# Attention products with V stationary, and heads that leave TensorE feature by token

## The chip, the cores and the metric

The kernel runs on all 8 NeuronCores of one Trainium2 chip as eight independent programs; nothing is exchanged between them. The metric is the device time of the slowest core in microseconds. Before the change it is 552.84 us, the median of 3 runs (552.25 to 553.66). Its engines are named as the profile names them: PE (TensorE matmuls), PEld (its loads of the stationary operand), DVE (VectorE), ACT (ScalarE), POOL (GpSimd) and SP (SyncE, which issues the DMAs).

## What is computed

A decoder trunk of two layers on 1024 tokens with 1024 features, in float32. Core c owns the 128 queries of block c; the keys are all tokens up to its own block, padded in front. Only the attention of layer 0 and its output projection matter here.

```python
# (A) sparse attention, 8 heads, one shared K and V of 64 features
p = jax.nn.softmax(logits, axis=-1)            # chosen keys only
ya = jnp.einsum('bhqk,bqkd->bqhd', p, v_sel)
# (B) stick-breaking attention, 8 heads, each with its own K and V
a = jnp.where(strict, jnp.exp(jax.nn.log_sigmoid(z) + after), 0.0)
yb = jnp.einsum('bhqs,bshd->bqhd', a, v)
y = jnp.concatenate([ya, yb], -1) @ w_out_even[i]
h = h + rms_norm(y, g[1])
f = swiglu(rms_norm(h, g[2]), w_ffn_in[layer], w_ffn_out[layer])
h = h + rms_norm(f, g[3])
```

Layer 1 has a gated spatial mixing in place of the attention, and then a SwiGLU of its own.

## The kernel before, in words

**Precision.** Each float32 operand is split into a bf16 high part and a bf16 low part, and a product is three bf16 matmuls: high by high, high by low, low by high. Weights come from HBM in groups of 128x2048 float32 (1 MB) through a ring of stage buffers. `split_hi` (L291, ACT; L287 for two groups on POOL) makes the high part of a group, `split_lo` (L297, DVE or POOL) the low part, and SP loads a stage again once the low part of its earlier group is made (`load`, L276).

**Order.** The order of work on each engine is written out by hand, and semaphores tie the engines together. On an engine nothing passes an instruction that waits. `his(act, end)` and `los(dve, end)` issue all splits up to a group at the place where they stand.

**Attention.** For each of the 8 stick-breaking heads (n = 0 to 7) and then the 8 sparse heads (n = 8 to 15), the attention weights [128 queries, 1024 keys] are turned by TensorE, four 128x128 blocks at a time (`turn`, L697), copied to bf16 by ACT (`copy_turned`, L989) and completed with a low part by DVE (`lo_turned`, L1281). Then `pv(n)` (L718 to L720) multiplies with V in 8 key tiles of 3 matmuls. The turned attention weights (128 keys x 128 queries) are stationary, and V (128 keys x 64 features) is moving, so a head comes out as queries by 64 features. All stick-breaking heads fill bank 7; a sparse head lands in bank 6 or 7.

In the stick-breaking part PE also makes the keys (`kb_half`, L337 to L339) and the logits z (L670); DVE does a clamp, a scan and a subtraction per head (L1264, L1273, L1274), and ACT an exponential and a logarithm. In the sparse part one iteration of the loop at L783 holds on PE `logits(h+2)` (L736), two `turn` halves and `pv(h+7)`; on DVE `mask(h+2)` (L1314), two `lo_turned` and `invert(h)`, which makes the reciprocal sum of the softmax (L1321); on ACT two `copy_turned`, `raise_p(h+2)` (L1019) and `scale(h-2)` (L1026), which writes a finished sparse head into `o_cat`, multiplied per query by its reciprocal.

**After the heads.** `o_cat` (queries by 1024 features) has to become features by queries for the output projection. For each quarter of its features `feat_hi` (ACT, L1031) and `feat_lo` (DVE, L1327) split it, `turn_feat` (PE, L777) turns four 128x128 blocks, and `feat_copy` (ACT, L1035) brings them to `featT`. The quarters of the stick-breaking heads go first. The last head's product stands after the first two turned quarters. Then `out_rows(0, ...)` projects in 4 weight groups of 12 matmuls (L330 to L332), and `boundary(0)` follows: squares, a reciprocal root on DVE, and the split and turn of the next input.

Around this point ACT issues the splits of groups 15 to 17, waits for the last turned quarter, and issues group 18; DVE issues the low parts of groups 15 to 18 in one run, and then the first instruction of the boundary (L1361).

## Time and profile before

| | before |
|---|---|
| median of 3 runs | 552.84 us |
| the profiled execution | 546.82 us |
| span of its slowest core (core 7) | 545.1 us |
| spans of the 8 cores | 535.9 to 545.1 us |
| mean granted clock of core 7 | 0.939 |
| PE busy | 480.9 us (88%) |
| DVE busy | 450.8 us (83%) |
| ACT busy | 334.4 us (61%) |
| chain that ended last | PE 45%, DVE 33%, DMA 9%, ACT 7% |

A busy share is an average over stages with different limits, so the stages are read one by one. A matmul's recorded duration holds its way through the array too: what a matmul costs in a dense row of them is the distance from one start to the next, the pitch. The granted clock has two levels here, 1.2 and 2.4 GHz, shown as 0.5 and 1.00. A float32 matmul that is no transpose is listed as two records.

### The profile page before, as it was taken

The numbers are of one execution on the slowest core, as the hardware profiler recorded it, in microseconds if no ns is written. First come the engines' busy times: TensorE is split into PE (matmuls) and PEld (weight loads), VectorE is DVE, ScalarE is ACT, GpSimd is POOL, SyncE is SP. The second block draws the span as 40 slices with busy tenths as digits, with TensorE's granted clock in tenths as the row PEclk, the third lists the DMA queues.
The fourth block names the chain that finished last, engine by engine and source line by source line (L and its number), as shares of the span: only waits on it lengthen the run. The fifth ranks groups of instructions, "written<-read, shape, count | busy, mean of one in ns | idle before, by whom it ended". The sixth has DMA issues, their size and how long they took to land.

```text
span 545.1 us, 7404 instructions; the slowest of 8 cores (535.9 to 545.1 us)
## 1 busy us (share of the span) xinstructions
PE 480.9 (88%) x2900; PEld 249.1 (46%) x2900; DVE 450.8 (83%) x573; ACT 334.4 (61%) x354; POOL 115.0 (21%) x69
## 2 busy tenths in 40 slices
PE   5969999998999779979699998598986888999994
PEld 2534555843454456644244443343453453444441
DVE  3973999648779899688859987789999979999994
ACT  5842444353634759854658765577767566887951
POOL 5700496580330349203000000000004000000000
PEclk9965999999599979999799999989999989999999
DMA  8999154010202204895599999967979999899941
GB/s 237 333 280 314 28 215 159 1 55 34 78 0 78 77 13 176 287 320 213 135 321 337 332 334 334 355 221 280 312 295 325 343 363 311 272 319 338 350 179 38
DMA packets 19794, 122.53 MB, mean 225 GB/s; under 512 B 2480, under 2 KB 3632, under 8 KB 6320
## 3 DMA queue, kind: packets, MB, share of 16 engines
q1 hardware_dynamic: 19616, 122.06, 66.8%
q8 instruction: 23, 0.38, 0.3%
q14 instruction: 11, 0.09, 0.1%
q10 hardware_dynamic: 144, 0.00, 0.0%
HBM read 120.88 MB, written 0.52 MB: 223 GB/s over the span
## 4 chain that ended last, share of the span: by engine, by line
PE 45%; DVE 33%; DMA 9%; ACT 7%; issue 5%; POOL 0%; SPq 0%; ACTq 0%; DVEq 0%; POOLq 0%
DVE w_lo L297 17%; DMA w_stage<-weights 6%; PE ps L330 6%; PE ps L331 5%; PE ps L332 5%; ACT w_hi L291 4%; PE ps L557 3%; PE ps L589 3%; PE ps L593 3%; PE ps L591 3%; PE ps L697 2%; DVE cum L1273 2%; PE ps L670 2%; PE ps L337 2%; PE ps L338 2%
## 5 line engine op out<-in xcount | busy, mean ns | idle before, releaser
L297 DVE TENSOR_TENSOR w_lo<-w_stage,w_hi 128x2048 bf16<-128x2048 f32 (+1 forms) x91 | 206.7, 2304 | 21.2 <-ACT w_hi L291 21.0
L291 ACT ACTIVATE w_hi<-w_stage 128x2048 bf16<-128x2048 f32 (+1 forms) x101 | 188.0, 1893 | 20.7 <-DMA w_stage<-weights 20.6
L330 PE MATMUL ps<-w_hi,featT 128*128 128x512 bf16 x256 | 100.0, 391 | 4.2 <-DVE w_lo L297 2.5
L331 PE MATMUL ps<-w_lo,featT 128*128 128x512 bf16 x256 | 99.6, 389 | 0.0
L332 PE MATMUL ps<-w_hi,featT 128*128 128x512 bf16 x256 | 99.4, 388 | 0.0
L297 POOL TENSOR_TENSOR w_lo<-w_stage,w_hi 128x2048 bf16<-128x2048 f32 x12 | 49.0, 4082 | 31.3 <-ACT w_hi L291 31.0
L529 POOL TENSOR_TENSOR gains<-gain,gain 128x1024 f32<-128x1024 f32 x3 | 7.1, 2361 | 182.8 <-DVE lo_tok L1466 157.2
L330 PEld LDWEIGHTS ps<-w_hi,featT 128*128 128x128 bf16 x256 | 25.6, 100 | 35.4 <-issue 4.6
L1213 DVE TENSOR_SCALAR_CACHE_REDUCE junk<-score,small 128x1024 bf16<-128x1024 f32 x31 | 39.6, 1278 | 1.0
L332 PEld LDWEIGHTS ps<-w_hi,featT 128*128 128x128 bf16 x256 | 25.6, 100 | 32.1 <-issue 3.3
L331 PEld LDWEIGHTS ps<-w_lo,featT 128*128 128x128 bf16 x256 | 25.6, 100 | 27.2 <-issue 1.7
L330 PE MATMUL ps<-w_hi,ffT 128*128 128x512 bf16 x88 | 33.5, 380 | 2.4 <-DVE w_lo L297 2.0
L338 PE MATMUL ps<-xa,w_hi 128*128 128x128 bf16 (+1 forms) x128 | 35.5, 303 | 0.0
L337 PE MATMUL ps<-xa,w_hi 128*128 128x128 bf16 (+1 forms) x128 | 35.5, 303 | 0.0
L339 PE MATMUL ps<-xa,w_lo 128*128 128x128 bf16 (+1 forms) x128 | 35.4, 302 | 0.0
L331 PE MATMUL ps<-w_lo,ffT 128*128 128x512 bf16 x88 | 33.4, 379 | 0.0
L332 PE MATMUL ps<-w_hi,ffT 128*128 128x512 bf16 x88 | 33.4, 379 | 0.0
L989 ACT ACTIVATE aT<-ps 128x512 bf16<-128x512 f32 x32 | 18.5, 594 | 14.7 <-PE ps L697 14.7
L1281 DVE TENSOR_TENSOR aT<-ps,aT 128x512 bf16<-128x512 f32 x32 | 21.2, 685 | 7.6 <-ACT aT L989 7.4
L1099 ACT ACTIVATE sg<-ps,small 128x256 f32<-128x256 f32 x22 | 10.4, 473 | 27.0 <-PE ps L332 22.4
L589 PE MATMUL ps<-w_hi,xa 128*128 128x512 bf16 x64 | 25.1, 393 | 0.0
L591 PE MATMUL ps<-w_lo,xa 128*128 128x512 bf16 x64 | 25.0, 391 | 0.0
(196 smaller groups left out, 886.6 us busy)
## 6 DMA issues: line engine op xcount, KB each, us to landing
w_stage<-weights SPq DMA_DIRECT2D x102, 1024.0 KB, 9.9
xT<-xT SPq DMA_DIRECT2D x8, 512.0 KB, 9.9
gain<-gains SPq DMA_DIRECT2D x7, 512.0 KB, 12.0
w_idx<-w_idx SPq DMA_DIRECT2D x8, 194.0 KB, 9.3
sw<-spatial_w SPq DMA_DIRECT2D x1, 1024.0 KB, 10.4
v_gain<-v_rows SPq DMA_DIRECT2D x1, 1024.0 KB, 12.1
v_bias<-v_rows SPq DMA_DIRECT2D x1, 1024.0 KB, 14.3
vis<-hidden SPq DMA_DIRECT2D x1, 512.0 KB, 19.6
```

The lines of the kernel that those rows point to most:

```text
L291: eng.activation(hi, src, ACT.Copy).then_inc(self.hi_done, 1)
L297: eng.tensor_tensor(self.w_lo[SLOT_OF[g]][:, a:b], self.stage[STAGE_OF[g]][:, a:b], self.w_hi[SLOT_OF[g]][:, a:b], ALU.subtract).then_inc( ...
L330: pe.matmul(out, x_hi, hi, start=first, stop=False)
L331: pe.matmul(out, x_hi, lo, start=False, stop=False)
L332: return pe.matmul(out, x_lo, hi, start=False, stop=last)
L337: pe.matmul(out, hi, x_hi, start=first, stop=False)
L338: pe.matmul(out, hi, x_lo, start=False, stop=False)
L339: return pe.matmul(out, lo, x_hi, start=False, stop=last)
L589: pe.matmul(out, x_hi, hi, start=first, stop=False)
L591: pe.matmul(out, x_hi, lo, start=False, stop=False)
L1213: link(dve, dve.tensor_scalar(self.junk16[:, :], self.score[:, :], self.thr_f, None, ALU.is_ge, ALU.add, accum_out=self.count))
L1281: dve.tensor_tensor(self.aT[n % 2][:, 1, half], self.ps[:, turn_bank(n, c), :], self.aT[n % 2][:, 0, half], ALU.subtract).then_inc(self.aT ...
```

## The change

V becomes the stationary operand (128 keys x 64 features) and the turned attention weights the moving one (128 keys x 128 queries). A head comes out as 64 features by 128 queries; the two heads of a pair fill partitions 0 to 63 and 64 to 127 of one bank. Nothing has to be turned any more, so the four quarter turns, their splits and copies go; ACT and DVE write the high and low parts straight into `featT`. The softmax's reciprocals now vary along the free dimension: for each pair `spread` makes two float32 matmuls whose stationary operand is the reciprocal column broadcast to 64 columns and whose moving operand is the identity. ACT copies the result to `r_a`, DVE multiplies the pair's heads with it into `o_a`, ACT makes its high part and DVE its low part. The last head's product and the last `spread` move behind the first weight group of the output projection.

```diff
-        self.o_cat = at("o_cat", [P, D], F32, 217)
+        self.o_a = at("o_a", [P, PAIRS, P], F32, 217)
+        self.r_a = at("r_a", [P, PAIRS, P], F32, 219)
...
-                    out = self.ps[:, 7, h * HD:(h + 1) * HD] if n < HEADS else self.ps[:, 6 + h % 2, 0:HD]
-                    if n == HEADS + 1:
-                        pe.wait_ge(q["ob_copied"], 1)
-                    elif n > HEADS + 1:
-                        pe.wait_ge(q["scaled"], h - 1)
+                    rows, pair = slice(HD * (h % 2), HD * (h % 2 + 1)), h // 2
+                    out = self.ps[rows, 7, pair * P:(pair + 1) * P] if n < HEADS else self.ps[rows, 6 + pair % 2, 0:P]
+                    if n == HEADS + 2:
+                        pe.wait_ge(q["ob_lo"], 1)
+                    elif n > HEADS + 2:
+                        pe.wait_ge(q["scaled"], pair - 1)
                     for j in range(NT):
                         a_hi, a_lo = (self.aT[n % 2][:, i, j * P:(j + 1) * P] for i in range(2))
                         v_hi, v_lo = ((v[:, j, h * HD:(h + 1) * HD] for v in self.vb) if n < HEADS else
                                       (v[:, j, :] for v in self.va))
-                        pe.matmul(out, a_hi, v_hi, start=j == 0, stop=False)
-                        pe.matmul(out, a_hi, v_lo, start=False, stop=False)
-                        ins = pe.matmul(out, a_lo, v_hi, start=False, stop=j == NT - 1)
+                        pe.matmul(out, v_hi, a_hi, start=j == 0, stop=False)
+                        pe.matmul(out, v_lo, a_hi, start=False, stop=False)
+                        ins = pe.matmul(out, v_hi, a_lo, start=False, stop=j == NT - 1)
                     ins.then_inc(q["pv_done"], 1)
...
+                def spread(pair):
+
+                    bank, at = (0, 0) if pair == PAIRS - 1 else (6 + pair % 2, P)
+                    for e in range(2):
+                        pe.wait_ge(q["inverted"], 2 * pair + e + 1)
+                        ins = pe.matmul(self.ps[HD * e:HD * (e + 1), bank, at:at + P],
+                                        self.cell(3, 2 * pair + e).to_broadcast([P, HD]), self.ident[:, :],
+                                        start=True, stop=True)
+                    ins.then_inc(q["spread"], 1)
...
-                turn_feat(0, 0)
-                turn_feat(0, 1)
-                pv(2 * HEADS - 1)
+                    if h and h % 2 == 0:
+                        spread(h // 2 - 1)
...
+                def head_chunk(k):
+
+                    pair = k % PAIRS
+                    if k == 0:
+                        pe.wait_ge(q["ob_lo"], 1)
+                    elif k >= PAIRS:
+                        pe.wait_ge(q["oa_lo"], pair + 1)
+                    part = self.featT[:, (2 if k < PAIRS else 0) + pair // 2, :, :]
+                    return part[:, pair % 2, :], part[:, 2 + pair % 2, :]
+
+                def last_head(i):
+
+                    if i == 1:
+                        spread(PAIRS - 1)
+                        pv(2 * HEADS - 1)
...
-                turn_feat(0, 2)
-                out_rows(0, G_WO, 4, lambda k: feat_chunk(0, k, FEAT_ORDER[0]),
-                         lambda i: turn_feat(0, 3) if i == 2 else None)
+                out_rows(0, G_WO, 4, head_chunk, last_head)
...
-                def scale(h):
-
-                    act.wait_ge(q["pv_done"], HEADS + h + 1)
-                    act.wait_ge(q["inverted"], h + 1)
-                    act.activation(self.o_cat[:, h * HD:(h + 1) * HD], self.ps[:, 6 + h % 2, 0:HD], ACT.Copy,
-                                   scale=self.cell(3, h)).then_inc(q["scaled"], 1)
+                def spread_copy(pair):
+
+                    act.wait_ge(q["spread"], pair + 1)
+                    bank, at = (0, 0) if pair == PAIRS - 1 else (6 + pair % 2, P)
+                    act.activation(self.r_a[:, pair, :], self.ps[:, bank, at:at + P], ACT.Copy
+                                   ).then_inc(q["spread_copied"], 1)
+
+                def oa_hi(pair):
+
+                    act.wait_ge(q["scaled"], pair + 1)
+                    act.activation(self.featT[:, pair // 2, pair % 2, :], self.o_a[:, pair, :], ACT.Copy
+                                   ).then_inc(q["oa_hi"], 1)
...
-                    if h >= 2:
-                        scale(h - 2)
                     if h == 1:
                         act.wait_ge(q["pv_done"], HEADS)
-                        act.activation(self.o_cat[:, HALF:D], self.ps[:, 7, :], ACT.Copy).then_inc(q["ob_copied"], 1)
-                        act.wait_ge(q["ob_copied"], 1)
-                        feat_hi(0, 2, self.o_cat)
-                        feat_hi(0, 3, self.o_cat)
-                    if h == 6:
-                        act.wait_ge(q["scaled"], 4)
-                        feat_hi(0, 0, self.o_cat)
-                scale(HEADS - 2)
-                feat_copy(0, 0)
-                scale(HEADS - 1)
-                feat_copy(0, 1)
+                        act.activation(self.featT[:, 2:4, 0:2, :], self.ps[:, 7, :].rearrange("p (a b n) -> p a b n", a=2, b=2),
+                                       ACT.Copy).then_inc(q["ob_hi"], 1)
+                    if h in (3, 5, 7):
+                        spread_copy(h // 2 - 1)
+                    if h in (5, 7):
+                        oa_hi(h // 2 - 2)
+                self.his(act, G_WO + 1 + AHEAD)
+                spread_copy(PAIRS - 1)
+                oa_hi(PAIRS - 2)
+                oa_hi(PAIRS - 1)
...
-                act.wait_ge(q["scaled"], HEADS)
-                feat_hi(0, 1, self.o_cat)
-                feat_copy(0, 2)
-                self.his(act, G_WO + 1 + AHEAD)
-                feat_copy(0, 3)
...
+                def oa_scale(pair):
+
+                    dve.wait_ge(q["spread_copied"], pair + 1)
+                    dve.wait_ge(q["pv_done"], HEADS + 2 * pair + 2)
+                    bank = self.ps[:, 6 + pair % 2, :]
+                    dve.tensor_tensor(self.o_a[:, pair, :], bank[:, 0:P], self.r_a[:, pair, :], ALU.mult
+                                      ).then_inc(q["scaled"], 1)
+
+                def oa_lo(pair):
+
+                    dve.wait_ge(q["oa_hi"], pair + 1)
+                    part = self.featT[:, pair // 2, :, :]
+                    dve.tensor_tensor(part[:, 2 + pair % 2, :], self.o_a[:, pair, :], part[:, pair % 2, :], ALU.subtract
+                                      ).then_inc(q["oa_lo"], 1)
...
-                    if h == HEADS - 2:
-                        feat_lo(0, 0, self.o_cat)
-                        feat_lo(0, 1, self.o_cat)
-                    if h == HEADS - 1:
-                        feat_lo(0, 2, self.o_cat)
+                    if h == 2:
+                        dve.wait_ge(q["ob_hi"], 1)
+                        dve.tensor_tensor(self.featT[:, 2:4, 2:4, :], self.ps[:, 7, :].rearrange("p (a b n) -> p a b n", a=2, b=2),
+                                          self.featT[:, 2:4, 0:2, :], ALU.subtract).then_inc(q["ob_lo"], 1)
+                    if h in (3, 5, 7):
+                        oa_scale(h // 2 - 1)
+                    if h == 7:
+                        oa_lo(0)
...
-                feat_lo(0, 3, self.o_cat)
+                oa_lo(1)
+                self.los(dve, G_WO + 1 + AHEAD)
+                oa_lo(2)
+                oa_scale(PAIRS - 1)
+                oa_lo(PAIRS - 1)
```

`turn_feat`, `feat_copy` and `feat_lo` stay for the later boundaries, with their counts shifted.

## Rows read from the trace of the kernel before

**Rows 1.** Busy time by stretch: PE, PEld, DVE, ACT, POOL, PEclk, DMA share, GB/s.
```profile
160.00:200.00 40.00, 32.17 (x242) 18.11 (x241) 36.03 (x33) 22.61 (x26) 10.52 (x11) 0.94 0.15 53
200.00:225.00 25.00, 23.47 (x346) 18.08 (x345) 21.18 (x50) 22.47 (x49) 18.93 (x7) 0.97 0.56 181
300.00:320.00 20.00, 20.00 (x109) 9.70 (x108) 19.50 (x19) 15.39 (x13) 0.00 (x0) 1.00 1.00 330
```

**Rows 2.** Timeline of PE, one iteration of the sparse heads: start, duration, instruction.
```profile
211.62 0.19 PE L718 MATMUL ps<-va_hi,aT 128*128 128x64 bf16 x1
...
212.31 1.03 PE L736 MATMUL ps<-ka,q_split_even 128*128 128x512 bf16 x4
213.18 1.15 PE L697 MATMUL ps<-ident,soft 128*128 128x128 f32 x8
214.16 0.19 PE L718 MATMUL ps<-va_hi,aT 128*128 128x64 bf16 x1
```

**Rows 3.** Timeline of DVE in the same iteration.
```profile
212.28 1.28 DVE L1281 TENSOR_TENSOR aT<-ps,aT 128x512 bf16<-128x512 f32 x2
...
214.86 1.28 DVE L1281 TENSOR_TENSOR aT<-ps,aT 128x512 bf16<-128x512 f32 x2
```

**Rows 4.** Busy time by stretch, as in rows 1, ahead of the SwiGLU.
```profile
255.00:260.00 5.00, 5.00 (x25) 2.25 (x23) 4.16 (x7) 1.79 (x3) 2.94 (x2) 1.00 0.00 0
```

**Rows 5.** Timeline of PE, a row of 128-column bf16 matmuls, first and 45th.
```profile
107.83 0.22 PE L337 MATMUL ps<-xa,w_hi 128*128 128x128 bf16 x1
...
110.28 0.22 PE L339 MATMUL ps<-xa,w_lo 128*128 128x128 bf16 x1
```

**Rows 6.** Line 718: loads of the turned weights as stationary operand, ns min/median/max.
```profile
L718 PEld LDWEIGHTS ps<-va_hi,aT x64: 96/98/98, 205.8 to 223.9; 128*128 128x128 bf16 x64
```

**Rows 7.** Timeline of PE in the stick-breaking part, around the first two products.
```profile
146.93 0.26 PE L718 MATMUL ps<-vb_hi,aT 128*128 128x64 bf16 x1
...
148.23 0.61 PE L337 MATMUL ps<-xa,w_hi 128*128 128x512 bf16 x1
...
161.24 0.19 PE L720 MATMUL ps<-vb_hi,aT 128*128 128x64 bf16 x1
161.37 1.98 PE L670 MATMUL ps<-kb,qb 64*128 64x512 f32 x4
```

**Rows 8.** Timeline of DVE: instructions that waited, time and releaser in brackets.
```profile
160.41 0.69 DVE L1258 TENSOR_TENSOR kb<-ps,row 128x512 f32<-128x512 f32 x1 [1.02 <-PE ps L339]
...
186.45 1.22 DVE L1264 SCALAR_TENSOR_TENSOR soft<-soft,ps 128x1024 f32<-128x1024 f32 x1 [0.38 <-ACT soft L977]
...
202.64 1.22 DVE L1314 CUSTOM_DVE_ANT_0 cum<-ps,mask 128x1024 f32<-128x1024 f32 x1 [0.62 <-PE ps L736]
```

**Rows 9.** Timeline of PE from head 6's product to the output projection.
```profile
200.18 0.26 PE L718 MATMUL ps<-vb_hi,aT 128*128 128x64 bf16 x1
...
201.48 1.12 PE L736 MATMUL ps<-ka,q_split_even 128*128 128x512 bf16 x4
...
222.13 0.19 PE L720 MATMUL ps<-va_hi,aT 128*128 128x64 bf16 x1
...
224.27 0.38 PE L330 MATMUL ps<-w_hi,featT 128*128 128x512 bf16 x1
```

**Rows 10.** Timeline of PE, 14 float32 matmuls (28 records) of 128 columns.
```profile
234.86 3.29 PE L863 MATMUL ps<-ident,ones 128*128 128x128 f32 x28
```

**Rows 11.** Timelines of ACT and DVE from the last head to the boundary.
```profile
225.72 5.52 ACT L291 ACTIVATE w_hi<-w_stage 128x2048 bf16<-128x2048 f32 x3
...
225.39 0.43 DVE L1327 TENSOR_TENSOR lo_tok<-o_cat,hi_tok 128x256 bf16<-128x256 f32 x1 [2.01 <-ACT hi_tok L1031]
227.68 8.90 DVE L297 TENSOR_TENSOR w_lo<-w_stage,w_hi 128x2048 bf16<-128x2048 f32 x4 [1.86 <-ACT w_hi L291]
236.49 0.68 DVE L1361 TENSOR_TENSOR ygg<-ps,gains 128x512 f32<-128x512 f32 x1
```

**Rows 12.** Line 938 of the kernel: ACT copies of 128 columns, ns min/median/max.
```profile
L938 ACT ACTIVATE qi<-ps x2: 270/276/281, 28.7 to 28.8; 128x128 f32<-128x128 f32 x2
```

More of the change, by code:

```diff
@@ L240, in __init__ @@
                  "relu_done scored v_ready v_copied v_hi v_lo va_copied va_hi va_lo ka_hi ka_lo ka_ready qa_hi qa_lo q_stacked q_copied kb_ready kb_copied "
-                 "z_ready raised_soft soft_done soft_masked sub_done a_done a_masked pv_done logits_ready masked raised inverted ob_copied "
-                 "scaled feat_hi feat_lo feat_turned feat_copied y_first y_squared gains_ready h_done h_squared rstd_ready hg_done "
+                 "z_ready raised_soft soft_done soft_masked sub_done a_done a_masked pv_done logits_ready masked raised inverted ob_hi ob_lo "
+                 "spread spread_copied scaled oa_hi oa_lo feat_hi feat_lo feat_turned feat_copied y_first y_squared gains_ready h_done h_squared rstd_ready hg_done "
                  "gated mult_done f_hi f_lo f_turned fT_copied gelu_done "
@@ L380, in program @@
         MIX_BANK = (6, 7, 4, 5)
-        FEAT_ORDER = ((2, 3, 0, 1),) + ((0, 1, 2, 3),) * 3
         def turn_bank(n, c):
@@ L809, in out_rows, with feat_chunk @@
                         ins.then_inc(used, 1)
-                def feat_chunk(s, k, order):
+                def feat_chunk(s, k):
                     if k % 2 == 0:
-                        pe.wait_ge(q["feat_copied"], QUARTERS * s + k // 2 + 1)
-                    part = self.featT[:, order[k // 2], :, :]
+                        pe.wait_ge(q["feat_copied"], QUARTERS * (s - 1) + k // 2 + 1)
+                    part = self.featT[:, k // 2, :, :]
                     return part[:, k % 2, :], part[:, 2 + k % 2, :]
+                def head_chunk(k):
[10 more added lines that the diff above has]
+                        pv(2 * HEADS - 1)
                 def in_block(g0, n, s, bank):
@@ L825, in in_block @@
                                 turn_feat(s, i)
-                        hi, lo = feat_chunk(s, k, FEAT_ORDER[s])
+                        hi, lo = feat_chunk(s, k)
                         ins = self.mm_tokens(pe, self.ps[:, bank, :], hi, lo, g, k % 4 * BANK, BANK, k == 0, k == KD - 1)
```

26 lines of the change are left out of this document (11 added, 15 removed).

## The prediction

> **What bounds the kernel now.** I read three views in this order. The busy time by stretch says which engine is full in the stage that the change touches: from 200 to 225 us PE is busy 23.47 of 25 us, DVE 21.18 and ACT 22.47, while from 160 to 200 us DVE leads (36.03 of 40) and PE has 32.17 [rows 1]. No engine has room for a large addition in the sparse heads. The timeline of one iteration of the sparse heads gives the sizes. On PE the product with V takes 212.31 - 211.62 = 0.69 us for 24 matmuls (0.029 us each), the logits 0.87 and the two turns 0.98, in all 2.54 us [rows 2]. DVE starts its turned parts every 214.86 - 212.28 = 2.58 us [rows 3]. So PE and DVE run side by side at the same pace, and what is added to either sets the pace by itself. Third, the chain of waits and the stretches behind the attention say whether a delay reaches the end. From 255 to 260 us the DMA engines are idle (share 0.00) [rows 4]: all stage buffers are full and wait for splits that stand behind the boundary. From 300 to 320 us they are full (1.00, 330 GB/s) [rows 1]. The load stream is started again by the splits after the boundary, so a later boundary moves it by the same amount, and nothing is fetched ahead meanwhile. I take a delay of the boundary as passed on in full.
>
> **The sum.** It is made against the profiled execution: span 545.1 us, time 546.82, which lies 6.0 us under the median of the runs shown (552.84). The difference is added to the median.
>
> (1) The product. The number of matmuls stays 24 per head, but 128 columns move in place of 64. A dense row of bf16 matmuls with 128 moving columns goes from 107.83 to 110.28 in 44 steps, 0.0557 us each [rows 5]. One product then takes 24 x 0.0557 = 1.34 us in place of 0.69: +0.65 us, on 16 heads 10.4 us of PE time. What is new is a stationary operand of 64 columns. No row has that shape. From below, it can't be faster than its moving columns (0.0557, or 0.053 at 2.4 GHz for 128 columns). From above I take a load that isn't hidden: half of the 98 ns that a 128-column load shows [rows 6], so 0.105 us. I take 0.0557, since in every dense row the load is hidden behind the columns.
>
> (2) What of it lies on the path in the stick-breaking part. Where DVE leads, a longer product is hidden; where DVE waits for PE or for ACT behind PE, it isn't. Head 0's product (146.93 to 148.23, 1.30 us at the 1.2 GHz level) stands ahead of the key products at whose end DVE waits 1.02 us for PE [rows 7, 8]. It grows by 1.3 us at that level; if the clock comes back at the same time as now, half of it is returned by columns that then run fast: 0.65. Heads 1 and 2 lie under DVE's scan and `choose`: 0. Head 3's product delays z(6), behind which DVE waits 0.38 us for ACT [rows 8]: 0.65. Heads 4 and 5 are hidden but for some 0.05. Head 6 starts at 200.18 and logits(2) at 201.48 at the low level, and DVE waits 0.62 for that logits [rows 8, 9]: between 0.65 and 1.3, I take 0.85. Together 2.2 us at the start of logits(2).
>
> (3) The sparse loop, from logits(2) at 201.48 to the end of head 14's product at 222.13 + 0.03 = 222.16: 20.7 us now [rows 9]. After the change PE needs 0.87 + 0.98 + 1.34 = 3.19 us in each of 6 iterations and 0.98 + 1.34 = 2.32 in the last two (no logits), with 0.1 for the slow start: 23.9 us. That is +3.2. The small waits of PE that lie in the 20.7 are used up. DVE needs 2.58 us plus one of `oa_scale` or `ob_lo` (below 0.7), so it stays just inside 3.19; in iteration 6, where PE has no logits, I add 0.3 for a turn that waits for DVE. DVE's `oa_scale` waits for ACT's `spread_copy`, which stands behind `raise_p`; queued behind that wait is `mask(h+2)`, some 0.4 us late, which the next turn but one still makes in time.
>
> (4) `spread` in iterations 2, 4 and 6: two float32 matmuls of 128 columns. Fourteen such take 3.29 us, 0.235 each [rows 10], so 0.47 per pair, 3 x 0.47 = 1.4 us on PE's path. The fourth stands behind the first weight group.
>
> (5) The change of shape. In front of the z matmuls, which use 64 of the array's rows, the start comes 0.13 us after the last product's matmul, 0.10 more than its pitch of 0.029 [rows 7]. Entering a 64-column shape may cost the same, or nothing. Some ten products on the path: 0 to 1.3 us, I take 1.0.
>
> So the end of head 14's product moves by 2.2 + 3.2 + 0.3 + 1.4 + 1.0 = 8.1 us.
>
> (6) The tail. Now ACT starts the split of group 15 at 225.72, 3.56 us after head 14's product, DVE runs four low parts from 227.68 to 236.49, and the boundary's first instruction follows at once: 14.3 us after that product [rows 9, 11]. The 16 quarter turns, 4 `feat_hi`, 4 `feat_copy` and 8 `scale` leave. After the change ACT has copied the last turned half while PE is in head 14's product, does `spread_copy(2)` and `oa_hi(1)` (about 0.28 each, as the 128-column copies [rows 12]) and starts group 15 right at that product's end, E. DVE makes the low parts of 15, 16, 17 from E + 1.95 at 2.2 each, to E + 8.6. Then come `oa_lo(2)` and `oa_scale(3)` (128 columns, 0.15 to 0.43, at most the 256-column one [rows 11], say 0.45 for both), ACT's `oa_hi(3)` 0.35, `oa_lo(3)` 0.2; only now may ACT split group 18 (1.85), and DVE follows with its low part (2.2): the boundary starts at E + 13.6. PE starts the projection at E, with the fourth `spread` and the last product (1.8) behind its first group: three groups of 2.6 end at E + 9.6, which is when `oa_lo(3)` comes, so PE waits little. The tail is thus 0.7 us shorter (14.3 - 13.6). What hides the last product here is the run of splits on DVE; SP's loads behind groups 15 to 17 are released some 3 us later than now, which is hidden, as the DMA hole shows [rows 4].
>
> The sum: 8.1 - 0.7 = +7.4 us. I take 0.2 off for holes of PE that fill and so keep the clock up: +7.2. The profiled execution would be at 554.0, and the median at 560.0 us.
>
> The Trainium skill bears on (1). "TensorE: Matmul & The Clock Gate", section "Weight-path perf modes", says that the fast load of the stationary operand needs a full 128 columns of a type other than fp32, and "TensorEngine Tiling (Array Packing)", section "Feature Incompatibilities", that column tiling excludes it. By the first page's "LDWEIGHTS" section, a plain load of 64 columns is an estimated 53 ns; if hidden, the sum stays as above. The same page's sustained figure of about 81 ns per load and matmul at 128 columns would make a product 1.94 us, the mild end of rival (a); the dense row disagrees with it for a full stationary operand, at 0.0557 us [rows 5].
>
> **The rivals.**
> (a) The narrow stationary operand is not hidden. With a pitch between 0.08 us (half way) and 0.105 us a product is 1.9 to 2.5 us, 0.6 to 1.2 more than I took, on some 11 products: +7 to +13 on top, a median of 567 to 573. For it: no row has the shape. Against it: the 98 ns loads vanish behind even 64 moving columns.
> (b) Faster than before: PE's added columns are covered and the tail decides. In the sparse loop ACT and DVE would have to be what paces it, so that PE's 0.65 fits into waits; then only (4)'s remainder is paid, and the projection's early start (now 2.1 us after head 14, then 0) with ACT's start of the splits 3.56 us earlier [rows 9, 11] gives up to 3 us: a median near 550. It decides if PE's pitch with 64 stationary columns is below 0.035 us. Against it: PE's 2.54 of 2.58 us [rows 2, 3].
> (c) The delay is there but partly returned behind the boundary. Splits that stand ready and DMA slack would give back 3 to 5 us: a median of 555 to 557. For it: groups 15 to 17 free their stages only 3 us later. Against it: the idle DMA [rows 4].
> (d) The product costs more and the tail does not shorten, as DVE's longer detour over ACT meets waits that I have not seen: +2 to +4, 562 to 564.
>
> **How the numbers follow.** The forecast with (d)'s lower half has 0.58, (a) 0.14, (b) 0.05, (c) 0.15, (d)'s rest 0.08. The range reaches down over (c) and up into the mild end of (a): 555 to 567.5. About 0.3% of the time, 1.7 us, is what a measurement of this kernel can tell from no change. Slower by over that has (forecast, a, c, d) 0.92, less 0.01 that a (c) gives nearly all back; faster 0.05, the same 0.04.
>
> **What would show each step.** In the changed profile: products at 0.056 us pitch and 1.34 us each; iterations of the sparse loop 3.2 us long with PE free of waits and DVE waiting for logits; `spread` at about 0.47 us; group 15's split right behind head 14's product; one wait of ACT's group 18 split ahead of the boundary; the boundary's first instruction at about 243.7 on core 7; the DMA hole before the SwiGLU as long as now. A pitch over 0.07, PE waits inside the loop, or a boundary to end distance that shrinks by more than 1 us would each make the prediction wrong.

## The result, and the profile after

The changed kernel takes 557.15 us (median of 8 runs, 554.71 to 559.79) against 552.21 us (median of 8 runs on the same chip): a ratio of 1.0086, 95% interval 1.0061 to 1.0111, so +4.9 us where +7.2 was forecast; the time lies in the range given, 555 to 567.5 us. On a second chip the same pair gave 1.0092 (1.0056 to 1.0128). The profiled execution took 558.58 us, its slowest core (core 4) 556.9. Four later kernels ran on a chip that was too uneven for close ratios; they are used for their traces.

The page of the changed kernel (core 4), its busy times and its chain:

```profile
PE 493.4 (89%) x2854; PEld 261.9 (47%) x2900; DVE 452.9 (81%) x578; ACT 329.2 (59%) x346; POOL 113.2 (20%) x69
...
PE 59%; DVE 23%; DMA 7%; ACT 6%; issue 4%; POOL 0%; SPq 0%; ACTq 0%; DVEq 0%; POOLq 0%
```

PE has 12.5 us more and the chain now runs 59% of the span over PE, 45% before. By stretch, core 7 (columns as in rows 1), in the heads:

```profile
160.00:200.00 40.00, 34.30 (x234) 20.88 (x234) 33.52 (x34) 21.33 (x27) 10.79 (x11) 0.91 0.13 50
200.00:225.00 25.00, 25.00 (x287) 20.11 (x287) 20.04 (x46) 17.89 (x36) 18.07 (x7) 1.00 0.75 235
```

From 200 to 225 us PE is busy without a hole (23.47 of 25 before, [rows 1]), while DVE falls from 21.18 to 20.04. PE now sets the pace of the sparse heads. The timeline of PE shows two iterations, one with a `spread` and one without:

```profile
206.57 1.04 PE L747 MATMUL ps<-ka,q_split_even 128*128 128x512 bf16 x4
207.44 1.04 PE L697 MATMUL ps<-ident,cum 128*128 128x128 f32 x8
208.41 0.24 PE L719 MATMUL ps<-aT,va_hi 128*64 128x128 bf16 x1
208.49 0.22 PE L720 MATMUL ps<-aT,va_lo 128*64 128x128 bf16 x1
...
209.55 0.32 PE L729 MATMUL ps<-ident,small 128*64 128x128 f32 x1
...
209.72 0.22 PE L721 MATMUL ps<-aT,va_hi 128*64 128x128 bf16 x1
...
210.09 1.04 PE L747 MATMUL ps<-ka,q_split_odd 128*128 128x512 bf16 x4
...
213.39 1.04 PE L747 MATMUL ps<-ka,q_split_even 128*128 128x512 bf16 x4
```

From logits to logits it is 213.39 - 210.09 = 3.30 us without `spread` and 210.09 - 206.57 = 3.52 with it, against 2.55 before in the iteration of [rows 2], from 212.31 to 214.86. The product's 24 starts lie between 208.41 and 209.72: 22 of the 23 steps, from 208.49, take 1.23 us, 0.0559 each. DVE, in the same stretch, now waits for the logits:

```profile
207.64 1.23 DVE L1333 CUSTOM_DVE_ANT_0 soft<-ps,mask 128x1024 f32<-128x1024 f32 x1 [0.61 <-PE ps L747]
...
211.16 1.23 DVE L1333 CUSTOM_DVE_ANT_0 soft<-ps,mask 128x1024 f32<-128x1024 f32 x1 [0.24 <-PE ps L747]
```

Line 719 as a group, the load of V as the stationary operand (answers to rows 6), and two rows of PE where a product begins (answers to rows 7):

```profile
L719 PEld LDWEIGHTS ps<-aT,va_hi x64: 106/110/110, 205.1 to 229.6; 128*64 128x64 bf16 x64
```

```profile
156.77 0.24 PE L719 MATMUL ps<-aT,vb_hi 128*64 128x128 bf16 x1
156.85 0.22 PE L720 MATMUL ps<-aT,vb_lo 128*64 128x128 bf16 x1
```

The load is recorded at 110 ns, longer than the 98 of 128 columns [rows 6], and yet costs nothing at a pitch of 56 ns. The first step of a product is 0.08 us, 0.024 over the pitch.

The tail of core 7, ACT and then DVE (start, duration, instruction, wait in brackets):

```profile
225.01 5.52 ACT L292 ACTIVATE w_hi<-w_stage 128x2048 bf16<-128x2048 f32 x3
...
234.09 0.31 ACT L1053 ACTIVATE featT<-o_a 128x128 bf16<-128x128 f32 x1 [3.20 <-DVE o_a L1347]
234.31 1.90 ACT L292 ACTIVATE w_hi<-w_stage 128x2048 bf16<-128x2048 f32 x1
```

```profile
226.96 6.70 DVE L298 TENSOR_TENSOR w_lo<-w_stage,w_hi 128x2048 bf16<-128x2048 f32 x3 [0.71 <-ACT w_hi L292]
...
236.24 2.29 DVE L298 TENSOR_TENSOR w_lo<-w_stage,w_hi 128x2048 bf16<-128x2048 f32 x1 [1.51 <-ACT w_hi L292]
238.45 0.68 DVE L1397 TENSOR_TENSOR ygg<-ps,gains 128x512 f32<-128x512 f32 x1
```

Head 14's product ends at 225.37 (last start 225.31), the boundary begins 13.1 us later (14.3 before, [rows 9, 11]). ACT's split of group 18 stands behind a wait of 3.20 us for DVE, and DVE then waits 1.51 us for it.

**Stretches over all eight cores.** The table gives medians in us, read from the starts of four instructions in each core's timeline: first z matmul, first projection matmul, first instruction of the first boundary, and that of the fourth. (On a few cores, the late ones of the changed kernel among them, the record of the first projection matmul is missing and a later one is read, some 0.4 us on; that moves no median.) The last column is for late cores: those whose first z matmul starts after 121.5 us (the median core is at 119 to 121). They are the ones that tend to end last.

| kernel | z to projection | projection to boundary | z to boundary | boundary to 4th | late cores, z to boundary |
|---|---|---|---|---|---|
| before, first profile | 100.4 | 12.2 | 112.8 | 300.7 | 114.8, 114.9 |
| before, again | 99.9 | 12.2 | 113.0 | 299.8 | 114.8 |
| changed, first profile | 106.4 | 13.0 | 120.1 | 305.1 | 120.1, 120.2 |
| changed, second chip | 105.7 | 13.0 | 118.7 | 299.8 | |
| before, columns doubled | 105.3 | 12.2 | 117.5 | 300.5 | |
| changed, half the columns | 100.0 | 14.5 | 114.5 | 299.6 | 115.4 |
| alternating halves | 99.6 | 14.8 | 114.7 | 300.6 | 116.1 |
| the same, select late | 100.5 | 13.6 | 113.9 | 300.0 | four of 114.3 |
| `spread` twice | 107.2 | 13.0 | 120.7 | 299.9 | 120.7, 120.7 |
| pairs, second chip | 101.5 | 12.5 | 113.9 | 299.5 | 115.3, 115.9 |

On the late cores, among which the forecast's core 7 was, the change costs 120.1 - 114.8 = 5.3 us; on the median core 5.7 (118.7 - 113.0) to 7.3 (120.1 - 112.8). The time of the slowest core, +4.9 and +5.0, is near the former.

The runs also give the span of every core in every execution, which shows more than the slowest core alone. Over the executions that the ratios are taken from, against the kernel before on the same chip:

| kernel | mean core span | slowest core |
|---|---|---|
| changed, second chip | +6.0 | +5.3 |
| before, columns doubled | +4.1 | +1.9 |
| changed, half the columns | +1.7 | +1.7 |
| alternating halves | +1.1 | -0.1 |
| the same, select late | +1.9 | +2.0 |
| pairs, second chip | +1.5 | +1.4 |

All are in us. The 95% interval of a mean is some 0.8 us to either side, that of a slowest core some 1.5.

### The profile page after: what moved, and what is told of

It reads as the page before. It is cut to its first block, busy times and chain, and to the rows that moved or that the text cites. A ratio compares the mean times of both kernels' runs of the same rounds, so it can differ in the third digit from the quotient of the medians.

```text
span 556.9 us, 7346 instructions; the slowest of 8 cores (549.2 to 556.9 us)
## 1 busy us (share of the span) xinstructions
PE 493.4 (89%) x2854; PEld 261.9 (47%) x2900; DVE 452.9 (81%) x578; ACT 329.2 (59%) x346; POOL 113.2 (20%) x69
## 4 chain that ended last, share of the span: by engine, by line
PE 59%; DVE 23%; DMA 7%; ACT 6%; issue 4%; POOL 0%; SPq 0%; ACTq 0%; DVEq 0%; POOLq 0%
DVE w_lo L298 11%; PE ps L333 10%; PE ps L331 9%; PE ps L332 9%; ACT w_hi L292 4%; DMA w_stage<-weights 4%; PE ps L557 3%; PE ps L697 2%; PE ps L593 2%; PE ps L591 2%; PE ps L589 2%; PE ps L670 2%; DMA kaki<-kika 2%; DVE cum L1292 2%; PE ps L340 2%
## 5 line engine op out<-in xcount | busy, mean ns | idle before, releaser
L333 PE MATMUL ps<-w_hi,featT 128*128 128x512 bf16 x254 | 102.5, 404 | 0.5
L332 PE MATMUL ps<-w_lo,featT 128*128 128x512 bf16 x247 | 99.6, 403 | 3.1 <-issue 2.0
L331 PE MATMUL ps<-w_hi,featT 128*128 128x512 bf16 x247 | 99.4, 402 | 2.0 <-DVE w_lo L298 1.5
L331 PEld LDWEIGHTS ps<-w_hi,featT 128*128 128x128 bf16 x256 | 26.2, 102 | 36.1 <-issue 12.6
L333 PEld LDWEIGHTS ps<-w_hi,featT 128*128 128x128 bf16 x256 | 26.2, 102 | 34.2 <-issue 12.3
L332 PEld LDWEIGHTS ps<-w_lo,featT 128*128 128x128 bf16 x256 | 26.3, 103 | 29.5 <-issue 10.4
L339 PE MATMUL ps<-xa,w_hi 128*128 128x128 bf16 (+1 forms) x126 | 34.4, 299 | 0.7 <-issue 0.7
L338 PE MATMUL ps<-xa,w_hi 128*128 128x128 bf16 (+1 forms) x124 | 33.5, 296 | 0.0
L1123 ACT ACTIVATE sg<-ps,small 128x256 f32<-128x256 f32 x22 | 10.4, 471 | 32.1 <-PE ps L333 27.5
L557 PE MATMUL ps<-xT,w_idx 128*128 128x512 f32 x32 | 18.1, 693 | 7.7 <-DMA xT<-xT 7.7
L593 PE MATMUL ps<-w_hi,xa 128*128 128x512 bf16 x62 | 23.8, 384 | 0.0
```

The costliest lines, as they stand in the source:

```text
L331: pe.matmul(out, x_hi, hi, start=first, stop=False)
L332: pe.matmul(out, x_hi, lo, start=False, stop=False)
L333: return pe.matmul(out, x_lo, hi, start=False, stop=last)
L338: pe.matmul(out, hi, x_hi, start=first, stop=False)
L339: pe.matmul(out, hi, x_lo, start=False, stop=False)
L557: pe.matmul(self.ps[:, c, :], self.w_idx[:, k, 0:P], self.xT[:, k, c * HALF:(c + 1) * HALF], start=k == 0, stop=k == KD - 1)
```

## The experiments

**The kernel before, unchanged.** 

> The kernel before, unchanged, profiled once more beside the other experiments. In the first two profiles the changed kernel is 6.6 us longer from the first z to the first boundary, and 4.4 us longer from there to the last boundary, where both run the same code. Theory: the second part is not the change but the granted clock of the last SwiGLU (0.81 to 0.93 in places, where the first profile of before has 1.00), so this profile will show the distance between first and last boundary anywhere from 300 to 306 us, and the distance from the first z to the first boundary again at 112.7 +- 1 us. Rival: the later part belongs to the change; then this profile shows 300.7 +- 1 us again and a clock of 1.00 there.

548.84 us beside a median of 548.19 on its chip. It is the base of the next three. z to boundary is 113.0 us, as expected, and its late core has the 114.8 us of the first profile. The 299.8 us from the first to the fourth boundary fit the theory as well as its rival, so this run alone does not say to what the 4.4 us belong; that is taken up under "Passing on".

**Only the columns.** V stays moving, but 128 of its columns in place of 64 (the neighbour head's, or the next key tile's where V is shared, a line that the cut leaves out), so that the outputs are not the reference's.

```diff
-out = self.ps[:, 7, h * HD:(h + 1) * HD] ...
+out = self.ps[:, 7, h // 2 * P:(h // 2 + 1) * P] ...
-v_hi, v_lo = ((v[:, j, h * HD:(h + 1) * HD] for v in self.vb) ...
+v_hi, v_lo = ((v[:, j, h // 2 * P:(h // 2 + 1) * P] for v in self.vb) ...
```

> The kernel before with the V operand of each product twice as wide: the turned weights stay stationary, and 128 columns move in place of 64 (the neighbour head's V, or the next key tile's), so the outputs of the attention heads are not the reference's. Everything else is as before. Theory (PE's columns are the cost): a product takes 1.34 us, and the first boundary comes 5 to 6 us later; the kernel is 1.009 to 1.011 of before. Rival 1 (the cost is in the new shape, the spreads or the detour over ACT): within 0.3% of before. Rival 2 (PE has room in the sparse loop): the boundary moves by under 2 us.

A product of it on PE, first and last row:

```profile
207.28 0.22 PE L719 MATMUL ps<-va_hi,aT 128*128 128x128 bf16 x1
...
208.56 0.22 PE L721 MATMUL ps<-va_hi,aT 128*128 128x128 bf16 x1
```

The same 0.0557 us with a full stationary operand. z to projection is 105.3 us, +5.4 over its base, where the change has +5.8 to +6.0: the added columns alone make nearly the whole loss of the heads. The boundary comes 4.5 us later (117.5), less than the 5 to 6 expected, and the ratio of 1.0035 (0.9997 to 1.0073) misses the expected 1.009 to 1.011. The mean core's +4.1 us agrees with the trace; the slowest core has only +1.9. In this profile every core starts its first z before 121 us and has 117.0 to 117.9 us from there to the boundary, so the last core reaches it at 237.3, no later than the late core before (237.9). Why the cores lie closer together here is not shown.

**Everything but the columns.** The changed kernel with 64 of its 128 queries in the products.

```diff
+a_hi, a_lo, half = a_hi[:, 0:HD], a_lo[:, 0:HD], out[:, 0:HD]
-pe.matmul(out, v_hi, a_hi, start=j == 0, stop=False)
+pe.matmul(half, v_hi, a_hi, start=j == 0, stop=False)
```

> The changed kernel with the moving operand of each product cut to 64 of the 128 queries; half of each head's results is left out, so the output is not the reference's. The 64-column stationary operand, the spreads and the new tail stay. Theory (columns are the cost, a 64-column load hides behind even 64 moving columns): pitch 0.029 to 0.032 us, a product 0.7 us, first z to first boundary 5 us shorter than in the changed kernel (some 114 us), time within 0.3% of before. Rival (a narrow stationary operand loads slowly, near 0.053 us, which 128 columns just cover): pitch stays at 0.05 or more, and the time stays within 0.2% of the changed kernel (1.007 to 1.010 of before).

```profile
207.55 0.22 PE L720 MATMUL ps<-aT,va_hi 128*64 128x64 bf16 x1
...
208.30 0.20 PE L722 MATMUL ps<-aT,va_hi 128*64 128x64 bf16 x1
```

23 steps take 0.75 us, 0.033 each, near the 0.029 of a full stationary operand: even with 64 moving columns the load, recorded at 113 ns here, is hidden but for some 0.004 us, so rival (a) is out. The heads are as short as before (100.0 us), but the ratio is 1.0037 (1.0001 to 1.0073), a little over the expected 0.3%: the tail takes 14.5 us from the projection on. That was new and is taken up below.

**Two products side by side.** Even key blocks go to output partitions 0 to 63 and odd ones to 64 to 127, by turns; the two partial sums are not added, so the outputs are not the reference's.

```diff
+for j in range(0, NT, 2):
+    for step in range(3):
+        for e in range(2):
+            ins = pe.matmul(outs[e], (v_hi, v_lo, v_hi)[step], (a_hi, a_hi, a_lo)[step], ...)
```

> The changed kernel with the 24 matmuls of a product dealt out in turn to the two halves of the output partitions: even key tiles to 0 to 63, odd key tiles to 64 to 127. The two partial sums are not added, so the output is not the reference's. It asks whether two products with 64-column stationary operands run side by side when neighbours go to different halves. Theory A (side by side): starts are some 0.028 us apart on average, a product takes 0.7 us, and the time falls by 5 us from the changed kernel, to within 0.3% of before. Theory B (one after the other): pitch 0.056, time as the changed kernel, 1.007 to 1.010 of before. I lean to A with 0.6.

```profile
210.06 0.22 PE L723 MATMUL ps<-aT,va_lo 128*64 128x128 bf16 x2
210.12 0.28 PE L723 MATMUL ps<-aT,va_hi 128*64 128x128 bf16 x4
210.23 0.22 PE L723 MATMUL ps<-aT,va_lo 128*64 128x128 bf16 x2
```

Two matmuls start every 0.056 us: from 210.06 to 210.23 six of them. All 128 columns are moved and the heads need 99.6 us, no more than before. Two 64-column stationary operands for different halves of the output run side by side. The ratio is 0.9997 (0.9965 to 1.0028). The Trainium skill says of the array's tiles in "TensorEngine Tiling (Array Packing)", section "Key Properties", that different ones can load and multiply in parallel; these rows agree, for bf16 at 0.056 us a pair.

**The tail: group 18 first.** ACT's split of group 18 moves ahead of the last pair's high part.

```diff
 oa_hi(PAIRS - 2)
+self.his(act, G_WO + 2 + AHEAD)
 oa_hi(PAIRS - 1)
```

> The changed kernel with one step moved: ACT makes the high part of group 18 ahead of the last pair's high part, not behind it. Theory: in the changed kernel DVE's last low part ahead of the boundary waits for that split (oa_scale, then ACT's oa_hi, then the split of 1.9 us, then DVE); moved, the split is ready when DVE comes: from the projection's start to the boundary 11.2 to 11.6 us in place of 13.0, the time 1.4 to 1.9 us under the changed kernel. Rival (PE's projection is as late as DVE there): under 0.5 us.

```profile
234.28 0.28 DVE L1348 TENSOR_TENSOR o_a<-ps,r_a 128x128 f32<-128x128 f32 x1
235.21 0.29 DVE L1355 TENSOR_TENSOR featT<-o_a,featT 128x128 bf16<-128x128 f32 x1 [0.65 <-ACT featT L1053]
235.41 2.28 DVE L298 TENSOR_TENSOR w_lo<-w_stage,w_hi 128x2048 bf16<-128x2048 f32 x1
```

DVE's wait of 1.51 for the split is gone, one of 0.65 is longer by 0.27, and projection to boundary is 11.9 us in place of 13.0. The order of ACT's two steps costs 1.1 us that a reorder gives back, less than the 1.4 to 1.9 expected. The time (ratio 1.0132, 0.9973 to 1.0292) can't tell it.

**The changed kernel, again.** 

> The changed kernel, unchanged, beside the other runs. Its first profile has 305.1 us from the first to the last boundary (the kernel before and three experiments: 299.6 to 300.7), with a granted clock down to 0.81 in the last SwiGLU. Theory: the loss of the attention part (119.4 us from first z to first boundary, against 112.7) comes back in every run, and the later 4.5 us is the clock of that execution: 300 to 302 us here, ratio to before 1.009 to 1.013. Rival: the change itself costs the last stage its clock: 305 us again and a ratio near 1.02.

On cores 2 to 5, whose granted clock is 0.93 or more, z to boundary is 118.6 to 120.5 us and the boundary to the fourth 296.8 to 301.0, in place of the 305.1 of the first profile. The ratio that was asked for comes from the second chip.

**Whole kernel in pairs.** All of the computation: both heads of a pair after the second is turned, matmuls going to the two halves in turn; five buffers for turned weights; in the tail the splits of groups 16 and 17 interleaved with the last `oa` steps.

```diff
+if n % 2 == 0:
+    return
 for j in range(NT):
+    for step in range(3):
+        for e in range(2):
+            ins = pe.matmul(out, (v_hi, v_lo, v_hi)[step], (a_hi, a_hi, a_lo)[step], ...)
```

> The changed kernel with the products of the two heads of a pair issued in turn, head by head, so that neighbouring matmuls go to different halves of the output partitions; five buffers for the turned weights in place of two (three of them in memory that is free at that time), and in the tail the last pair's scaling ahead of DVE's low part of group 16, its low part ahead of that of 17, ACT's high parts of 17 and 18 behind them. Full computation. Theory (two 64-column products run side by side, as the alternating kernel showed: 0.7 us for 24): PE's share of a pair is 1.34 us as in the kernel before; the stick-breaking part is back at 42 us from the first product's place to logits(0), the sparse part at 21 to 22 us, the tail near 13: 548 +- 1.5 us where before has 548.2, a ratio of 0.996 to 1.001, and 6 us under the changed kernel. Rival (the interleaving of two accumulation groups or the later products cost waits): above 1.004.

> The whole computation: products two heads at a time, whose matmuls go in turn to the two halves of the output partitions, five buffers for turned weights, and the tail with the splits of groups 16 and 17 moved behind the reciprocals. If two 64-column products running side by side give back PE's time, the time is 5 to 8 us below the changed kernel's, a ratio to the kernel before of 0.997 to 1.003: attention up to the boundary 113.9 us against 112.0 to 112.7 before and 119.4 after. If the gain of the first look was only a quiet execution, the ratio is that of the changed kernel, about 1.009.

```profile
206.22 0.28 PE L727 MATMUL ps<-aT,va_hi 128*64 128x128 bf16 x4
206.33 0.22 PE L727 MATMUL ps<-aT,va_lo 128*64 128x128 bf16 x2
...
211.01 1.22 PE L699 MATMUL ps<-ident,soft 128*128 128x128 f32 x8 [0.47 <-DVE aT L1309]
```

```profile
PE ps L699 <- DVE aT L1309: 3.2, 4, 1.3
```

The first look had 557.08 us beside 563.57 on an uneven chip. On the second chip it is 549.17 us, ratio 1.0027 (0.9997 to 1.0057), 3.6 us under the 1.0092 of the changed kernel by the two ratios: less than the 5 to 8 us expected, and over the 0.996 to 1.001 expected for the first look. On the median core 118.7 - 113.9 = 4.8 of the 5.7 us in attention come back. PE now waits 3.2 us for turned weights in four turns (second row block, core 7 from 195 to 225 us: waited for, us in all, times, longest), against 1.1 before in the same stretch; that this is what is left, as a pair of products in one piece makes PE's work arrive unevenly for ACT and DVE, is argued and not tested. It doesn't beat the kernel before.

**The pairs with the tail of the change.** 

> The pairs of the last run with the tail as in the changed kernel. Theory: what the tail's order is worth shows as the difference: from the projection's start to the boundary 14.5 to 15 us (as in the alternating kernel, 14.8) against 13 with the other order; the time 1 to 2 us above the run before. Rival: no difference, since PE's projection ends as late.

Projection to boundary is 14.5 us on the median core, as expected, against 12.5 with the other order. On the cores where GpSimd's select (below) doesn't lie over the splits, it is 13.4 us from ACT's split of group 15 to the boundary, and 11.4 in the pairs with their own tail: the order alone is worth 2.0 us.

**Each `spread` matmul twice.**

```diff
-for e in range(2):
+for e in (0, 0, 1, 1):
```

> The changed kernel with each of the two float32 matmuls of a spread made twice, one after the other (first half, first half, second half, second half), so the result is the same. My own forecast priced a float32 matmul of 128 columns at 0.235 us whatever came before it: the four then start 0.235 apart and a spread lasts 0.94 us, and attention up to the boundary is 3 x 0.47 = 1.4 us longer than in the changed kernel. The other theory, that two small-output matmuls for different halves of the output partitions run side by side: the first and second are some 0.2 us apart (same half), the second and third start together or nearly, the third and fourth are some 0.2 us apart again, about 0.6 us in all, and attention is some 0.6 to 0.9 us longer.

```profile
209.56 0.32 PE L729 MATMUL ps<-ident,small 128*64 128x128 f32 x1
209.72 0.27 PE L729 MATMUL ps<-ident,small 128*64 128x128 f32 x1
209.77 0.60 PE L729 MATMUL ps<-ident,small 128*64 128x128 f32 x6
210.31 1.04 PE L747 MATMUL ps<-ka,q_split_odd 128*128 128x512 bf16 x4
```

The logits come at 210.31 in place of 210.09: two more float32 matmuls cost 0.22 us, and three `spread` on the way to the projection 0.66 (26.16 against 25.50 us from the third logits to the projection). My own price of 0.47 falls, the second theory's 0.6 to 0.9 us of longer attention holds. A pair costs 0.22 us where PE has no hole (3.52 - 3.30). The single records show why. The 28 records of [rows 10], with a full stationary operand, start 0.11 us apart, so eight of them span 0.78 us from first start to last; the eight of the doubled `spread` start at 209.56, 209.72, 209.77, 209.82, 209.89, 209.93, 210.00 and 210.10, in 0.54. Float32 matmuls for the two halves of the output overlap, and the first also starts before the product's last (209.72), which goes to the other half.

**The changed kernel on a second chip.** 

> The changed kernel unchanged, on another chip, timed against the kernel before. If the measured loss is the kernel's own, the ratio is 1.006 to 1.013 here as well, the attention up to the boundary is 119.4 us in the median over the cores (112.0 to 112.7 before), and the stretch from the first boundary to the fourth is 300 us as in the kernel before, so that the 4.5 us which the last SwiGLU of the first profile of the changed kernel was longer by do not come back. If they were a part of the change, that stretch is 305 us again and the ratio is above 1.015.

553.33 us beside 547.74, ratio 1.0092 (1.0056 to 1.0128), and attention is 118.7 us, 0.7 under the expected. The boundary to the fourth is 299.8 us: the loss of the heads is the kernel's own, the 4.5 us behind them are not.

**What stretches the tail.** In the alternating kernel VectorE's three low parts take 8.5 us on four of the eight cores. Core 1, its low parts on DVE, GpSimd's select over the spatial weights, and the group of the low parts with min/median/max in ns:

```profile
225.23 8.50 DVE L298 TENSOR_TENSOR w_lo<-w_stage,w_hi 128x2048 bf16<-128x2048 f32 x3 [0.81 <-ACT w_hi L292]
```

```profile
226.00 3.39 POOL L537 TENSOR_SCALAR_AFFINE_SELECT sw<-sw 128x2048 f32<-128x2048 f32 x1 [6.09 <-DMA sw<-spatial_w]
```

```profile
L298 DVE TENSOR_TENSOR w_lo<-w_stage,w_hi x4: 2277/2291/4094, 225.2 to 236.3; 128x2048 bf16<-128x2048 f32 x4
```

One split takes 4.09 us in place of 2.29 while the select runs, which itself needs 3.39 in place of 2.01. The times fit turns and not sharing: the first split ends at 225.23 + 2.29 = 227.52, the select 1.9 us later at 229.39, and the next split 2.1 us after that, at 227.44 + 4.09 = 231.53. Both kernels have this select; before, it stretches a split on three of the eight cores, in the changed kernel on one or none, and in the alternating kernel on seven. The select waits for its transfer, so a kernel whose heads end earlier moves its splits into it. The test puts the select behind the first boundary's gains:

```diff
-pool.wait_ge(q["sw_landed"], 16)
-pool.affine_select(out=self.sw[:, :, :], ...)
 self.pool_los(pool, G_F0 + 14, G_D0)
 gains(1)
+pool.wait_ge(q["sw_landed"], 16)
+pool.affine_select(out=self.sw[:, :, :], ...)
```

> The kernel of the alternating product (even and odd blocks of keys to the two halves of the output partitions, their sums not added) with one more edit: GpSimd's select over the spatial weights stands behind the first boundary's gains instead of ahead of them. If that select is what stretches VectorE's low parts of groups 15 to 17 (in the run without this edit 8.5 us for three on the cores where the two overlap, 6.7 where they don't, one split of them 4.09 us instead of 2.29), the three take 6.7 us on all eight cores, the stretch from the first projection matmul to the boundary is 13.0 us instead of 14.8, and attention up to the boundary 112.5 us or less instead of 114.0, a ratio to the kernel before of 0.996 to 0.999. If the stretched split has another cause (the transfers, the cores' clock), the 8.5 us stay on some cores.

Core 7, DVE and then POOL:

```profile
227.24 6.70 DVE L298 TENSOR_TENSOR w_lo<-w_stage,w_hi 128x2048 bf16<-128x2048 f32 x3 [0.81 <-ACT w_hi L292]
...
259.72 1.92 DVE L349 SCALAR_TENSOR_TENSOR small<-small 128x1 f32<-128x1 f32 x1
261.68 0.16 DVE L353 SCALAR_TENSOR_TENSOR small<-small 128x1 f32<-128x1 f32 x1
261.88 0.22 DVE L349 SCALAR_TENSOR_TENSOR small<-small 128x1 f32<-128x1 f32 x1
```

```profile
259.63 2.01 POOL L539 TENSOR_SCALAR_AFFINE_SELECT sw<-sw 128x2048 f32<-128x2048 f32 x1
```

On all eight cores the three now take 6.70 us, and projection to boundary is 13.6 us in place of 14.8: the cause of the stretched splits is shown. The other expectations were missed: 13.0 for that stretch, 112.5 or less for attention (113.9), and a ratio of 0.996 to 0.999, which is 1.0038 (1.0002 to 1.0074). The select now lies over the chain of tiny operations that makes the reciprocal root, and one of them, 0.22 us by itself, takes 1.92. From the boundary to the first multiplication of the SwiGLU it is 24.2 us in place of 22.8. So 1.2 us were won and 1.4 lost: the collision was moved, not removed. Whether the kernel became slower by it is not resolved, as the two intervals overlap. The Trainium skill states in "GPSIMD Engine Reference", section "Specifications", that GpSimd shares its SBUF interfaces with VectorE and contends with instructions that have two SBUF inputs. The stretched split has two. The one-element operation of 1.92 us, which also reads two, shows it for an operation that moves next to nothing.

## Why the prediction was near, step by step

**(1), the pitch**, was right: 0.056 us, and rival (a) is out.

**(2), the stick-breaking part**, 2.2 us and some 0.2 of (5), came near in its total on the cores it was read from: from z to logits(2) the late cores took 79.8 to 80.2 us before and take 81.8 and 82.0 after, +1.9. It fails on the others: the median goes from 77.2 to 80.9, +3.7. Core 0, before and then after, its DVE rows with the wait in brackets:

```profile
182.53 1.22 DVE L1264 SCALAR_TENSOR_TENSOR soft<-soft,ps 128x1024 f32<-128x1024 f32 x1 [0.38 <-ACT soft L977]
...
195.27 0.69 DVE L1281 TENSOR_TENSOR aT<-ps,aT 128x512 bf16<-128x512 f32 x1 [0.36 <-ACT aT L989]
```

```profile
183.80 1.22 DVE L1283 SCALAR_TENSOR_TENSOR soft<-soft,ps 128x1024 f32<-128x1024 f32 x1 [1.13 <-ACT soft L998]
...
197.60 0.69 DVE L1300 TENSOR_TENSOR aT<-ps,aT 128x512 bf16<-128x512 f32 x1 [1.41 <-ACT aT L1010]
```

Head 3's product costs 1.13 - 0.38 = 0.75 us, as forecast (0.65). But "heads 4 and 5 are hidden but for some 0.05" is 1.41 - 0.36 = 1.05: head 5's product comes at the 1.2 GHz level and goes from 191.97 to 194.43, 2.46 us in place of 1.25 (190.55 to 191.80). The cover was judged at full clock. On the late cores the total of (2) was near by luck and not by its entries: of the two, core 4 waits 1.83 us at this place and core 2 waits 0.28, where the late cores before wait not at all. The late cores have their 1.2 GHz stretch elsewhere: granted 0.50 from 145 to 150 us and 1.00 from 188 to 194, before and after.

**(3) to (5), the sparse loop.** From logits(2) to the end of head 14's product it was 20.7 us and is 225.37 - 199.97 = 25.4: +4.7, where (3) and (4) and eight entries of (5) give 3.2 + 0.3 + 1.4 + 0.8 = 5.7. The iteration of 3.19 and an entry of 0.1 are right (3.30). Step (4) failed: "0.47 per pair" is 0.22, as the doubled `spread` shows, 0.7 us less for three. I had added two matmuls of a full 128 stationary columns [rows 10] one behind the other; these two go to different halves of the output and overlap. (The 0.235 each was also a little high: it held the last record's way through the array, and the starts lie 0.22 apart.) The 0.3 for iteration 6 is not there either: PE has no hole between 200 and 225 us.

**(6), the tail**, was forecast 0.7 us shorter. It is 14.33 - 13.08 = 1.25 us shorter on core 7, and 1.26 on the late cores. The order of events was nearly as written, with the wait of ACT for DVE (3.20) and of DVE for ACT's group 18 (1.51). Two steps were mis-sized: ACT's first split starts at 225.01, 0.36 us ahead of the product's end and not at it, and the split of group 18 (234.31) doesn't wait for `oa_lo(3)` on DVE (234.44), for which the sum had 0.2. What was not seen is the select: on core 1 of the same profile it lies over the splits, and projection to boundary is 14.8 us.

**The sum.** On the late cores the parts measure 1.9 + 4.7 - 1.3 = +5.3 (their loop goes from 20.5 to 25.2 us), in place of 2.4 + 5.7 - 0.7 = 7.4, and 5.3 is also the 114.8 to 120.1 of the table. The 2.1 us too much are 0.5 of (2) and its entries, 1.0 of the loop, which is step (4) and iteration 6, and 0.6 of (6). The boundary's first instruction came at 238.45 on core 7, not 243.7: core 7 was a late core before and none after (first z at 121.71 and 118.34), while the late cores have it at 243.0. A start on a named core isn't to be forecast from one profile. The chance given for a slower kernel, 0.92, is not the sum of the four it names, which is 0.95.

**Passing on.** The delay is passed on behind the boundary: the distance to the fourth is 300.7 and 299.8 us before, and 299.8 after on the second chip. The DMA hole is as before: over the cores it lasts 7.1 to 10.4 us before and 7.1 to 9.5 after, and on core 7 it ends 27.9 us behind the boundary's first instruction in both. The stretch in which it begins after, share 0.05:

```profile
258.00:262.00 4.00, 4.00 (x17) 1.64 (x16) 3.15 (x6) 1.16 (x2) 1.89 (x1) 0.83 0.05 20
```

So rival (c), a partly returned delay, is out in its mechanism, though the time is near its 555 to 557. The first profile of the changed kernel had 4.5 us more in that distance, at a granted clock of 0.90 to 0.94 over the cores in the last SwiGLU (before 0.97 to 1.00), with 0.81 granted in places (on core 7 from 259 to 262 us), a value that neither profile of the kernel before has. The two later profiles don't have the 4.5 us on cores with a clock of 0.93 or more, so they are not the change's. They are not of that one execution either: all eight executions on that chip have a mean clock of 0.92 to 0.93, against 0.95 on the second chip, and the kernel before is slower there too (552.21 against 547.74 us). The 0.2 us taken off for the clock can't be resolved.

Rival (b), a faster kernel, needed a pitch below 0.035 us. The alternating halves reach 0.028 per matmul, and there the change is even, not faster; with the select out of the tail's way it is not faster either (1.0038). (d) asked for waits in the tail that take the gain back. That takes place where the select collides, on core 1 of the first profile and on none of the second chip's.

## What to carry to other kernels

Price a swap of the two operands by its moving columns: here 64 more per matmul cost 0.65 us a head, more than the transposes that fell away were worth, since the splits on ACT and DVE set the length of the tail, which became only 1.25 us shorter. If an operand leaves half of the output partitions unused, alternate the halves from matmul to matmul: this gave the whole of the added columns back where the partial sums were not added, and 4.2 of 5.8 us up to the projection (105.7 to 101.5) in the whole computation. Look at the mean over the cores beside the slowest one: the doubled columns cost 4.1 us by the first and 1.9 by the second. And before shortening a stage on VectorE, look what GpSimd does at the time to which the work moves: an overlap costs up to the length of GpSimd's instruction, most of all in a chain of tiny operations.

## What the runs showed of the hardware

- A load of 64 stationary columns is recorded longer than one of 128 (110 against 98 ns) and is hidden all the same behind 128 moving columns (0.056 us); behind 64 the pitch is 0.033 us, against 0.029 with 128 stationary columns.
- Two bf16 matmuls with 64 stationary and 128 moving columns for different halves of the output start 0.056 us apart as a pair, 0.028 each.
- Float32 matmuls with 64 stationary and 128 moving columns for different halves of the output overlap as well: two more added 0.22 us, 0.11 each, against 0.22 each in a row with a full stationary operand [rows 10].
- A VectorE split of 2.29 us takes 4.09, and a one-element operation of 0.22 us takes 1.92, while GpSimd's select over 128x2048 float32 runs.
